# Weight halves kept in DRAM against weights split anew in every block: a fused mixer layer in fp32-by-three-products

**Profiler page.** The page is one execution under the profiler, slowest core; times in us unless marked ns, Lnnn a source line. Parts: engine busy times, 40 slices in busy tenths (PEclk is TensorE's granted clock), DMA queues, the critical chain, the costliest instruction groups (busy, mean ns, idle before and its releaser), DMA issues.

```text
span 2814.8 us, 39211 instructions
## 1 busy us (share of the span) xinstructions
PE 2770.4 (98%) x15840; PEld 2342.1 (83%) x15840; DVE 1580.6 (56%) x2157; ACT 1223.7 (43%) x1742; POOL 400.0 (14%) x451
## 2 busy tenths in 40 slices
PE   6999999999999999999999999999999999999998
PEld 4878788889888898878888798888988889888897
DVE  7755583375734756356653566525674265743656
ACT  4633345234462444624445244452444434543344
POOL 1535310011001110011000110001101011000111
PEclk9999999999999999999999999999999999999999
DMA  9988777446764557645675456754567545664455
GB/s 375 354 319 296 280 247 253 165 139 220 245 231 165 168 192 264 214 160 171 209 276 191 150 180 230 263 184 143 188 236 257 180 148 196 227 225 172 149 198 176
DMA packets 178453, 607.84 MB, mean 216 GB/s; under 512 B 18592, under 2 KB 18848, under 8 KB 176736
## 3 DMA queue, kind: packets, MB, share of 16 engines
q1 hardware_dynamic: 171392, 581.01, 58.9%
q0 software_dynamic: 6624, 24.12, 2.3%
q10 hardware_dynamic: 256, 0.20, 0.0%
HBM read 532.57 MB, written 72.48 MB: 215 GB/s over the span
## 4 chain that ended last, share of the span: by engine, by line
PE 90%; DVE 4%; DMA 2%; ACT 2%; issue 1%; SPq 0%; ACTq 0%; POOL 0%; POOLq 0%; DVEq 0%
PE A L1455 31%; PE F L1466 17%; PE A L1558 9%; PE A L1580 7%; PE F L1497 6%; PE R L1497 5%; PE A L1497 3%; PE F L1455 3%; PE F L1580 2%; DVE w_lo L1021 1%; PE R L1610 1%; DMA halves<-w_lo 1%; PE F L1637 1%; PE A L1652 1%; PE F L1631 1%
## 5 line engine op out<-in xcount | busy, mean ns | idle before, releaser
L1021 DVE TENSOR_TENSOR w_lo<-w_raw,w_hi 128x1024 fp32r<-128x1024 f32 (+1 forms) x311 | 412.8, 1328 | 224.9 <-ACT w_hi L745 223.7
L1455 PE MATMUL A<-w_hi,h_hi 128*128 128x512 f32 (+1 forms) x1408 | 533.5, 379 | 0.0
L1455 PE MATMUL A<-w_lo,h_hi 128*128 128x512 f32 (+1 forms) x1408 | 523.7, 372 | 0.0
L1455 PE MATMUL A<-w_hi,h_lo 128*128 128x512 f32 (+1 forms) x1408 | 523.4, 372 | 0.0
L745 ACT ACTIVATE w_hi<-w_raw 128x1024 fp32r<-128x1024 f32 (+1 forms) x311 | 328.7, 1057 | 396.1 <-PE R L1497 106.4
L1455 PEld LDWEIGHTS A<-w_hi,h_hi 128*128 128x128 f32 x1408 | 264.6, 188 | 55.7 <-issue 8.7
L1455 PEld LDWEIGHTS A<-w_hi,h_lo 128*128 128x128 f32 x1408 | 264.6, 188 | 46.5
L1455 PEld LDWEIGHTS A<-w_lo,h_hi 128*128 128x128 f32 x1408 | 265.0, 188 | 42.7 <-issue 0.2
L1466 PE MATMUL F<-h_hi,w_hi 128*128 128x512 f32 x736 | 291.6, 396 | 7.8 <-DMA a_rows<-a_g 4.8
L1466 PE MATMUL F<-h_lo,w_hi 128*128 128x512 f32 x736 | 288.3, 392 | 0.0
L1466 PE MATMUL F<-h_hi,w_lo 128*128 128x512 f32 x736 | 288.2, 392 | 0.0
(11 more groups left out here) (278 smaller groups left out, 5583.9 us busy)
## 6 DMA issues: line engine op xcount, KB each, us to landing
w_hi<-halves SPq DMA_DIRECT2D x266, 512.0 KB, 3.7
w_lo<-halves SPq DMA_DIRECT2D x266, 512.0 KB, 4.6
w_raw<-in_w_stream SPq DMA_DIRECT2D x113, 512.0 KB, 5.5
w_raw<-pieces SPq DMA_DIRECT2D x112, 512.0 KB, 5.4
w_raw<-m_pieces SPq DMA_DIRECT2D x84, 512.0 KB, 3.7
halves<-w_hi SPq DMA_DIRECT2D x38, 512.0 KB, 4.8
halves<-w_lo SPq DMA_DIRECT2D x38, 512.0 KB, 6.0
xy<-in_x SPq DMA_DIRECT2D x32, 512.0 KB, 6.2
```

The source lines that it names most:

```text
L1021: V.tensor_tensor(w_lo[:, s % RING, 0:n], w_raw[:, u % RAW, 0:n], w_hi[:, s % RING, 0:n].bitcast(fp32), ALU.subtract).then_inc(w_split, 1)
L1455: last = mm(banks[t][:, 0:width], src[ia][:, k, t * P:(t + 1) * P], w_[iw][:, s % RING, kk * width:(kk + 1) * width], start=(k == 0 and n ...
```

**Timings so far.**

| | before |
|---|---|
| median of 3 runs | 2813.35 us |
| profiled execution, its time / its span | 2816.53 us / 2814.8 us |
| TensorE busy (PE) | 2770.4 us (98%) |
| VectorE busy (DVE) | 1580.6 us (56%) |
| ScalarE busy (ACT) | 1223.7 us (43%) |
| HBM read / written | 532.57 MB / 72.48 MB |
| DMA share, 60 to 260 us / 790 to 960 us | 0.86 / 0.49 |
| PE busy, 790 to 960 us | 170.00 of 170.00 us |
| PE busy, 960 to 1140 us | 179.50 of 180.00 us |
| first up-projection product (L1558) of block 2 starts | 946.45 us |
| granted TensorE clock | 0.995 |

**Reference program.**

```python
h = rms_norm(x, norm_w[l]) * (1.0 + scale[:, None]) + shift[:, None]
p = h @ w_in[l]
gq, gk, gv, gz, glr, hq, hf, hi, hz, mg = jnp.split(p, IN_SPLITS, axis=-1)
...
o_g = chunk_gated_state(gq * GLA_DK ** -0.5, gk, gv, log_a)          # shapes left out
o_h = chunk_gated_state(silu(hq) * HG_DK ** -0.5, k_h, hi, log_f)
...
g_a, g_b = jnp.split(jax.nn.sigmoid(mg + merge_b[l]), 2, axis=-1)
m = g_a * (o_g @ w_up_gla[l]) + g_b * (o_h @ w_up_hgrn[l])
x = x + gate[:, None] * (m @ w_out[l])
return rms_norm(x, final_norm_w)
```

**Patch.** Every slot of every block is loaded raw and split; nothing is stored to or loaded from `halves`. Slots 3 to 60 that were loaded as halves (38 in each of blocks 1 to 7, so 266) get one raw load in place of two loads of halves, a split on ScalarE and one on VectorE. The seven-product scheme and the sums of weights in `m_pieces` and `pieces` stay. A merge slot whose weight is an unsummed piece (product 0, 1 or 5) is gathered from two slots of the weight stream, as product 5 was before.

```diff
 BLOCKS = 8
 KEPT = range(RING, OUT0)
+HALVES = ()
 T_OF = {2: 0, 3: 1, 4: 2, 6: 3}
...
     if b == 0:
         return not empty(b, s)
-    return s not in KEPT or s in (41, 50, 59) or (s in SEVEN and SEVEN[s][1] in (*T_OF, 5))
+    return s not in HALVES
 
 
 USES = [(b, s) for b in range(BLOCKS) for s in range(SLOTS) if from_raw(b, s)]
 USE = {v: u for u, v in enumerate(USES)}
+FIRST_T = USE[1, PAIR_AT[1] + 2]
...
     if s in SEVEN:
-        return s in MG_SLOT and MG_SLOT[s][0] % 2 == 0
+        return False
     return s in KEPT and not from_raw(1, s)
...
                 dst = w_raw[:, r, 0:slot_width(s)]
-                if seven(b, s) and SEVEN[s][1] == 5:
-                    at = PAIR_AT[SEVEN[s][0]] + 3
-                    src = w_stream[at:at + 3:2, :, 512:1024].rearrange("g p n -> p g n")
+                if seven(b, s) and SEVEN[s][1] not in T_OF:
+                    p, n = SEVEN[s]
+                    at, f = PAIR_AT[p] + (3 if n == 5 else 0), 0 if n == 0 else 512
+                    src = w_stream[at:at + 3:2, :, f:f + 512].rearrange("g p n -> p g n")
                     dst = w_raw[:, r, 0:1024].rearrange("p (g n) -> p g n", g=2)
...
-                            if USES[u + RAW] == (1, PAIR_AT[1] + 2):
+                            if u + RAW == FIRST_T:
                                 for i in range(4):
                                     sp.wait_ge(m_b_out[i], 48)
```

**Estimate beforehand.** The prediction took TensorE to bound the kernel: 2813.35 us, less 7.8 us for two waits in block 0, plus 0.7 us for blocks 1 to 7, gave 2806.3 us, range 2802 to 2820.

**Effect.** Slower: a run takes 0.65% more time than it did.

| | before | changed |
|---|---|---|
| median | 2813.4 us (6 runs, 2810.6 to 2814.8) | 2832.5 us (6 runs, 2826.8 to 2835.7) |
| ratio | | 1.0065, 95% interval 1.0054 to 1.0075 |
| profiled execution, its time / its span | 2816.5 / 2814.8 us | 2826.8 / 2825.0 us |
| TensorE busy | 2770.4 us (98%) | 2774.2 us (98%) |
| VectorE / ScalarE busy | 1580.6 / 1223.7 us | 1909.6 / 1492.7 us |

What follows compares the result with a forecast made beforehand.

Steps and rivals of the forecast that it cites:

- TensorE bounds the kernel: Whole kernel: TensorE has next to no idle time from block 1 on, so only its idle time can be given back.
- in sum they are hidden: Added splits, 281 us on ScalarE and 353 us on VectorE, leave both under TensorE's 2770 us.
- The tight place: Blocks 1 to 7, start of merge gates: o_lo moves by 1 to 3 us, still in time for the up projection.
- The 2.7 us of gaps: VectorE's idle gaps ahead of o_lo, taken off the three inserted splits of 1.2 us.
- 0.1 us per block: Blocks 1 to 7: allowance for new TensorE waits from the added splits, +0.7 us in all.
- The two waits of block 0: Block 0: TensorE's waits for w_lo (3.0 us) and a_rows (4.8 us) go without the stores, -7.8 us, nothing behind swallowing it.
- the 3.0 us wait for w_lo: Block 0: TensorE's wait while a split is held 12.8 us by stores still reading the halves; expected to go.
- The other side: Blocks 1 to 7: in-order queues of ScalarE and VectorE slip more, TensorE waits 2 us more per block, 2819.6 us.
- the 0.21 for slower: Whole kernel: chance given to the change being slower by over 0.2%.
- the stretch that was named: Blocks 1 to 7, start of the merge gates, where VectorE is nearly gapless and the queues might slip.
- the 7.8 us of block 0: Block 0: gain expected from dropping the stores, also kept in the slower case's 2813.35 - 7.8 + 14.

**Why the prediction was wrong.**

Outcome and main cause. The kernel went from 2813.4 to 2832.5 us, 19.1 us more, and the main cause is three short stalls of TensorE in each of blocks 1 to 6, together 2.4 us a block, and one of 1.0 us in block 7: 15.6 us in all. With 7 of the 40 newly split slots of a block loaded as halves again (13, 14, 15, 31, 32, 33, 60) the time from block to block fell from 345.36 back to 342.93 us and the kernel to 2807.1 us; with 7 others (21 to 26, 42) it stayed at 345.35 us and 2834.3 us. It is where a split stands in an engine's program order that costs, not how much work the splits are. The other 3.5 us are put down to block 0 by difference. Two steps failed, 4 and 5 below: blocks 1 to 7 cost 15.6 us and not 0.7 us, and block 0 gave nothing in place of 7.8 us.

1. "TensorE bounds the kernel, and what can be gained is only its idle time": right. Memory traffic fell by 31%, and no block behind the first became shorter than in the kernel before.

2. "A split costs 1.06 us of ScalarE and 1.33 us of VectorE, and in sum they are hidden": the prices were near (1.06 and 1.29 us; there were 280 of them, not 266), but the sum says little. VectorE was busy for 1909.6 us, 68% of the span, and TensorE waited for it all the same. Busy shares give the average; a wait arises where the slack of one chain is smaller than the splits that go in ahead of it, here 0 and 0.7 us at two places and 4.0 us at a third.

3. "The tight place is o_lo ahead of the up projection; it moves by 1 to 3 us and holds": right in that it held. Its slack went from 3.4 us to 0.4 us, the far end of what was allowed, and TensorE did not wait there. But it was not the place where time was lost. The 2.7 us of gaps that it took off are not in the rows it names, which show one gap, of 0.95 us.

4. "0.1 us per block": this step failed, by 2.3 us in each of blocks 1 to 6 and 0.9 us in block 7. One consumer in the stretch was checked, and not the ones further down the same queue. The numbers lay in the trace of the kernel before: the second merge add ahead of slot 38 ended at 967.96 us for a product at 968.68 us (slack 0.7 us), behind VectorE operations that take 1.75 us in place of 1.22 us while GpSimd sums there; lf_lo of the decay chain ended at 827.85 us for a product at 831.83 us (slack 4.0 us, with two splits of ScalarE and some of VectorE going in ahead of it); and in front of the first output product TensorE already stood still for a moment (start-to-start 0.37 us, where 0.23 us is the rule), which is a chain with no slack at all: it is 1.10 us now. With the split of slot 60 alone taken away the kernel took 2827.8 us, 4.7 us less, which is the cost of that last place.

5. "The two waits of block 0 go with the stores, -7.8 us, and nothing can swallow it": this step failed too. In the trace of the changed kernel neither product waits any more, but the gain was swallowed inside block 0. In the changed kernel's fastest execution the first output product of block 0 comes 5.3 us sooner than before (360.26 against 365.59 us); in the run with slots 21 to 26 and 42 as halves, whose time is close to the median, it comes 1.5 us later (367.09 us). With less traffic GpSimd's stores of weight pieces land sooner, and its arithmetic then runs beside the decay chain of VectorE: four operations took 3.4 us in place of 1.2 us, TensorE waited 5.0 us, and ran slowly for a while behind it; a second such meeting follows near 245 us. With GpSimd's second round held until the decay chain was through, and nothing else touched, the product came at 356.28 us, 9.3 us sooner than in the kernel before, and the kernel took 2823.6 us against 2815.6 us for the kernel before beside it. Less the 15.6 us of the other blocks that is 7.6 us gained in block 0, the size that was forecast. It is not the price of the stores alone, though: the hold was not tried with them, and with the stores alone put back into the changed kernel it took 2830.1 us, no more than without them. Nor were the stores all of the 3.0 us wait for w_lo: the split that ended it took 3.34 us in place of 1.22 us, beside GpSimd, and in the run with only slot 60 as halves, and so stored, the same product still waited 2.8 us.

6. The other side was named: queues of ScalarE and VectorE that slip, 2 us in each of seven blocks, 2819.6 us, inside the 0.21 for slower. The mechanism is what happened, and its 14 us are near the 15.6 us measured. The place is so in part only: 1.0 us a block arises behind the stretch that was named, 1.4 us at the decay sums and at the first output product, which were not, so the closeness of the sum is luck in part. The time was higher still, as the 7.8 us of block 0 that this sum kept were not there. From trace to trace the account closes: 2816.5 us for the profiled execution before, 1.5 us more in block 0 and 15.6 us more behind it give 2833.6 us, the time of the profiled run with slots 21 to 26 and 42 as halves.

The Trainium skill says in "GPSIMD Engine Reference", Specifications, that GpSimd shares its SBUF interfaces with VectorE and contends with VectorE instructions that have two SBUF inputs. The trace agrees: 3.42 us against 1.22 us for those with two SBUF operands, while pk, whose first input is in PSUM, takes 1.40 us the pair with GpSimd busy and without.

What stays open: the split of the 1.0 us at slot 38 among the splits before it. With slots 31 to 33 as halves it is gone; with them alone split and their neighbours as halves it is gone too. Only the fastest of the changed kernel's six executions was traced, so that the five others met GpSimd's round in full is inferred from two variants with times close by (2834.3 us, and 2827.8 us with slot 60 as halves). Why a round falls early or late was followed only to the landing of one piece store.

**What to carry to other kernels.**

Before work is put into an in-order queue, look up for every consumer behind it, through to the point where the queue next idles, how much earlier its result is ready than it is needed, and set that beside the work that goes in ahead of it; this decides, not the busy share. Here a slack of 3.4 us held and one of 4.0 us did not. A regular gap of a tenth of a microsecond in front of one product, block after block, marks a chain with no slack. And seven slots out of 40 kept on the old path gave 2807.1 us against 2813.7 us before and 2832.5 us for the whole change; what it has over the kernel before came from block 0, where GpSimd's round fell at a harmless time, and the blocks behind take what they took before.

Traffic that is taken away moves everything that waited for it forward, also work on an engine that disturbs another; what a faster engine will now run beside belongs in the sum.

**What the runs showed of the hardware.**

- VectorE operations with two SBUF operands take 2.8 times as long beside GpSimd arithmetic (3.42 against 1.22 us for 128x1024; for 128x512 up to 2.88 against 0.69 us; and 1.75 us for 128x1024 beside GpSimd operations with 128x256 operands). The one with a PSUM operand that was seen both ways, pk of 128x512, did not slow: 1.40 us the pair.
- While TensorE stood still for 5.0 us the granted clock fell, and the next products were issued every 0.43 us in place of 0.23 us. The stretches of the run with slots 21 to 26 and 42 as halves, with the columns us, busy of PE, PEld, DVE, ACT and POOL, granted clock, DMA share, GB/s:

```profile
136.00:141.00 5.00, 0.00 (x0) 0.00 (x0) 5.00 (x4) 1.54 (x2) 4.51 (x3) 0.76 0.47 184
141.00:145.00 4.00, 3.98 (x9) 3.10 (x10) 3.92 (x4) 1.93 (x3) 3.68 (x3) 0.50 0.67 237
146.00:160.00 14.00, 14.00 (x67) 11.69 (x66) 3.11 (x3) 9.22 (x11) 6.56 (x5) 1.00 0.48 182
```

A clock of 0.50 is 1.2 GHz, 1.00 is 2.4 GHz. The ten slow products cost about 2 us more, so that the 5.0 us wait was worth about 7 us. The stalls of 0.8 us in the later blocks left the clock at 1.00.
